# Final norm of a transformer block: where the squares are summed, and how the last tokens of the down projection are grouped

### Which function is being tuned?

```python
x = x + g2[:, None, :] * ((jax.nn.silu(ug) * uv) @ w_down[l])   # w_down: 2816 x 1024
...
return rmsnorm(x, final_g)

def rmsnorm(x, g):
    xf = x.astype(jnp.float32)
    y = xf * lax.rsqrt(jnp.mean(xf * xf, axis=-1, keepdims=True) + EPS)
    return (y * g.astype(jnp.float32)).astype(x.dtype)
```

### Which lines change?

The squares of token blocks 0, 1 and 2 leave ScalarE: GpSimd squares each evicted tile in f32 and adds it to a running sum, the last add of a block writes bf16, and TensorE sums over the features with one matmul per block, placed after tile 17 (blocks 0 and 1) and after tile 25 (block 2). Tokens 1536 to 2047 are handled as two blocks of 256, so the down stage has 24 tiles of 512 columns and 16 of 256; for these 16 ScalarE squares and TensorE sums per tile as before, on 256 columns. The scaling by VectorE is placed after tiles 19 and 20 (eight tiles each, four each after 18 to 21 before), 27, 28, 34 and 35 and after the end; the last scaling is eight tiles of 256 tokens on VectorE alone. Stores follow the same blocks; the load of the last residual input stays where it was in the queue's order. The diff, without the list of semaphores:

```diff
 KEND = NP + 8
 
 
-DTILE = [(m, t) for m in range(8) for t in range(2)] + [(m, t) for t in (2, 3) for m in range(8)]
-
-FIN = {18: [(0, m) for m in range(4)], 19: [(0, m) for m in range(4, 8)], 20: [(1, m) for m in range(4)],
-       21: [(1, m) for m in range(4, 8)], 27: [(2, m) for m in range(4)], 28: [(2, m) for m in range(4, 8)]}
+
+TOK = [(0, 512), (512, 512), (1024, 512), (1536, 256), (1792, 256)]
+DTILE = [(m, t) for m in range(8) for t in range(2)] + [(m, t) for t in (2, 3, 4) for m in range(8)]
+ND = len(DTILE)
+
+FIN = {19: [(0, m) for m in range(8)], 20: [(1, m) for m in range(8)], 27: [(2, m) for m in range(4)],
+       28: [(2, m) for m in range(4, 8)], 34: [(3, m) for m in range(4)], 35: [(3, m) for m in range(4, 8)]}
 
 
 def up_count(n, half):
...
           for m, a in enumerate([TMP + 16384, PB] + [QS + 5632 * i for i in range(5)] + [W0 + 6144])]
     x2b = [alloc("x2b%d" % t, [128, 8, 512], F32, at=a) for t, a in enumerate((HY, VT, CA, HY))]
 
+    fsum = [alloc("fsum%d" % i, [128, 512], F32, at=CA + 16384 + 2048 * i) for i in range(2)]
+    fsq = alloc("fsq", [128, 512], F32, at=CA + 20480)
+    fsb = [alloc("fsb%d" % i, [128, 512], BF16, at=CA + 22528 + 1024 * i) for i in range(2)]
+
     psum = nc.alloc_psum_tensor("psum", [128, 4096], F32)
     psv = psum.rearrange("p (b n) -> p b n", n=512)
     MODB, YB, DB = 3, 4, 5
...
 
     def cols(t):
         return slice(t * 512, (t + 1) * 512)
+
+    def tok(t):
+        return slice(TOK[t][0], sum(TOK[t]))
+
+    def x2t(t, m):
+
+        return x2b[t][:, m, :] if t < 3 else x2b[3][:, m, (t - 3) * 256:(t - 2) * 256]
 
     def xbm(t, m):
         return xb[t][m // 4][:, m % 4, :]
...
         load_x2(0)
         e.wait_ge("gb_mul", 2 * NFC)
         load_x2(2)
-        for t in range(4):
+        for t in range(5):
             if t == 2:
                 e.wait_ge("ov0", 128)
                 load_x2(3)
             for m in range(8):
-                if t < 3:
-                    e.wait_ge("fin_dve", 8 * t + m + 1)
-                elif m in (2, 5):
-                    e.wait_ge("fin_pool", 1 + m // 3)
-                else:
-                    e.wait_ge("fin_dve", 24 + m + 1 - (m + 1) // 3)
-                h.dma_start(out=outT[m * 128:(m + 1) * 128, cols(t)], in_=x2b[t][:, m, :]).then_inc(sem["ov%d" % t], 16)
-        for t in range(4):
+                e.wait_ge("fin_dve", 8 * t + m + 1)
+                h.dma_start(out=outT[m * 128:(m + 1) * 128, tok(t)], in_=x2t(t, m)).then_inc(sem["ov%d" % t], 16)
+        for t in range(5):
             e.wait_ge("ov%d" % t, 128)
 
 
...
                 e.wait_ge("up_mm", 4 * NFC)
                 for m in range(2, 8):
                     load_d(m)
-        for i in range(2):
-            e.wait_ge("fin_act", i + 1)
-            e.wait_ge("rstd", 8)
-            h.tensor_tensor(x2b[3][:, 2 + 3 * i, :], x2b[3][:, 2 + 3 * i, :], rstd2[1][:], ALU.mult).then_inc(sem["fin_pool"], 1)
+
+        n = 0
+        for d in range(24):
+            m, t = DTILE[d]
+            x2, total = x2t(t, m), fsum[t % 2]
+            e.wait_ge("dn_dve", d + 1)
+            if m == 0:
+                if t == 2:
+                    e.wait_ge("dn_sq", 30)
+                h.tensor_tensor(total[:], x2, x2, ALU.mult).then_inc(sem["dn_sq"], 1)
+                n += 1
+            else:
+                e.wait_ge("dn_sq", n)
+                h.tensor_tensor(fsq[:], x2, x2, ALU.mult).then_inc(sem["dn_sq"], 1)
+                e.wait_ge("dn_sq", n + 1)
+                if m == 7 and t == 2:
+                    e.wait_ge("st3_mm", 1)
+                h.tensor_tensor(total[:] if m < 7 else fsb[t % 2][:], total[:], fsq[:], ALU.add).then_inc(sem["dn_sq"], 1)
+                n += 2
 
 
     def pe_program(h, sem):
...
 
         def stats(q):
             if q < 8:
-                m, b = q, STB[3]
+                m, out, sq = q, bank(STB[3]), sq2[q % 4][:]
             else:
-                m, t = DTILE[q - 8]
-                b = 4 + t
+                m, t = DTILE[q + 16]
+                out, sq = bank(4 + t - 3, 256), sq2[q % 4][:, 0:256]
             e.wait_ge("sq_act", q + 1)
-            h.matmul(bank(b), ones_bf[:], sq2[q % 4][:], start=m == 0, stop=m == 7).then_inc(sem["st_mm"], 1)
+            if q == 8:
+                e.wait_ge("rstd_ln", 6)
+            h.matmul(out, ones_bf[:], sq, start=m == 0, stop=m == 7).then_inc(sem["st_mm"], 1)
+
+        def stats3(t):
+
+            e.wait_ge("dn_sq", (29, 30, 45)[t])
+            h.matmul(bank(4 + t), ones_bf[:], fsb[t % 2][:], start=True, stop=True).then_inc(sem["st3_mm"], 1)
 
 
         for k in range(CH0 + 96):
...
             if d >= 4:
                 e.wait_ge("dn_dve", d - 3)
             for kc in range(ka, kb):
-                mm = h.matmul(bank(d % 4), wd[m][:, kc, :], gbuf[kc][:, cols(t)], start=kc == 0, stop=kc == NFC - 1)
+                mm = h.matmul(bank(d % 4, TOK[t][1]), wd[m][:, kc, :], gbuf[kc][:, tok(t)], start=kc == 0, stop=kc == NFC - 1)
             if kb == NFC:
                 mm.then_inc(sem["dn_mm"], 1)
 
...
         for d in range(4):
             down_part(d, NFC - 1, NFC)
         e.wait_ge("up_dve", 8 * NFC)
-        for d in range(4, 32):
+        for d in range(4, ND):
             down_part(d, 0, NFC)
-            for q in range(0 if d == 4 else d - 2, d - 1):
-                stats(8 + q)
-        stats(38)
-        stats(39)
+            if d == 17:
+                stats3(0)
+                stats3(1)
+            elif d == 25:
+                stats3(2)
+            elif d >= 26:
+                stats(d - 18)
+        stats(22)
+        stats(23)
 
 
     def act_program(h, sem):
...
         def square(q, src):
             if q >= 4:
                 e.wait_ge("st_mm", q - 3)
-            h.activation(sq2[q % 4][:], src, AF.Square).then_inc(sem["sq_act"], 1)
+            n = 512 if q < 8 else 256
+            h.activation(sq2[q % 4][:, 0:n], src, AF.Square).then_inc(sem["sq_act"], 1)
 
         def make_rstd(r, b):
+
+            n = 512 if r < 7 else 256
             if 2 <= r < 6:
                 e.wait_ge("nt_stt", 8 * (r - 1))
             elif r >= 6:
                 e.wait_ge("fin_dve", 8 * (r - 5))
-            h.activation(rstd2[r % 2][:], bank(b), AF.Ln, bias=EPS, scale=1.0 / D).then_inc(sem["rstd_ln"], 1)
+            h.activation(rstd2[r % 2][:, 0:n], bank(b, n), AF.Ln, bias=EPS, scale=1.0 / D).then_inc(sem["rstd_ln"], 1)
             e.wait_ge("rstd_ln", r + 1)
-            h.activation(rstd2[r % 2][:], rstd2[r % 2][:], AF.Exp, scale=-0.5).then_inc(sem["rstd"], 1)
+            h.activation(rstd2[r % 2][:, 0:n], rstd2[r % 2][:, 0:n], AF.Exp, scale=-0.5).then_inc(sem["rstd"], 1)
 
         def denom(g):
 
...
             silu(f, 1)
             taps(2 * f + 1, 1)
 
-        for d in range(32):
+        for t in range(2):
+            e.wait_ge("st3_mm", t + 1)
+            make_rstd(4 + t, 4 + t)
+        for d in range(24, ND):
             m, t = DTILE[d]
             e.wait_ge("dn_dve", d + 1)
-            square(8 + d, x2b[t][:, m, :])
-            if d == 17:
-                e.wait_ge("st_mm", 8 + 15)
-                make_rstd(4, 4)
-                e.wait_ge("st_mm", 8 + 16)
-                make_rstd(5, 5)
-            elif d == 26:
-                e.wait_ge("st_mm", 8 + 24)
+            square(d - 16, x2t(t, m))
+            if d == 25:
+                e.wait_ge("st3_mm", 3)
                 make_rstd(6, 6)
-        for m in (2, 5):
-            h.activation(x2b[3][:, m, :], x2b[3][:, m, :], AF.Copy, scale=p_nfg[:, m:m + 1]).then_inc(sem["fin_act"], 1)
-        e.wait_ge("st_mm", 8 + 32)
-        make_rstd(7, 7)
+            elif d == 33:
+                e.wait_ge("st_mm", 16)
+                make_rstd(7, 4)
+        e.wait_ge("st_mm", 24)
+        make_rstd(8, 5)
 
 
     def dve_program(h, sem):
...
 
         def final_norm(t, m):
             e.wait_ge("rstd", 5 + t)
-            h.scalar_tensor_tensor(x2b[t][:, m, :], x2b[t][:, m, :], p_nfg[:, m:m + 1], rstd2[t % 2][:], ALU.mult, ALU.mult).then_inc(sem["fin_dve"], 1)
+            h.scalar_tensor_tensor(x2t(t, m), x2t(t, m), p_nfg[:, m:m + 1], rstd2[t % 2][:, 0:TOK[t][1]], ALU.mult, ALU.mult).then_inc(sem["fin_dve"], 1)
 
         def taps(n, k):
             ci = n % 2 * NFC + n // 2
...
             taps(n, 0)
             taps(n, 1)
 
-        for d in range(32):
+        for d in range(ND):
             m, t = DTILE[d]
-            if t == 0 or t == 3:
+            if t == 0 or t >= 3:
                 e.wait_ge("nt_stt", 8)
-            e.wait_ge("xd%d" % t, 32)
+            e.wait_ge("xd%d" % min(t, 3), 32)
             e.wait_ge("dn_mm", d + 1)
-            h.scalar_tensor_tensor(x2b[t][:, m, :], bank(d % 4), g2m[:, m:m + 1], x2b[t][:, m, :], ALU.mult, ALU.add).then_inc(sem["dn_dve"], 1)
+            h.scalar_tensor_tensor(x2t(t, m), bank(d % 4, TOK[t][1]), g2m[:, m:m + 1], x2t(t, m), ALU.mult, ALU.add).then_inc(sem["dn_dve"], 1)
```

(10 more changed lines are left out.)

### What does the profiler show before the change?

How to read it: one execution, slowest core, us unless ns; L and a number is a source line. 1 busy time by engine, 2 the same in 40 slices (tenths; PEclk the granted TensorE clock), 3 DMA queues, 4 the chain that set the end, 5 groups by cost and what they waited for, 6 DMA issues and landing times.

```text
span 869.1 us, 11893 instructions; the slowest of 8 cores (866.1 to 869.1 us)
## 1 busy us (share of the span) xinstructions
PE 782.4 (90%) x4099; PEld 352.1 (41%) x4099; DVE 522.7 (60%) x616; ACT 427.2 (49%) x519; POOL 254.3 (29%) x193
## 2 busy tenths in 40 slices
PE   0348999999789999699999999999999999999993
PEld 0123444454334444243444444444444444444441
DVE  1538697766544487968777777777777721115233
ACT  1237457777887777457545445454544511112111
POOL 2002003331214354422444453535445250000001
PEclk9999999999999999999999999999999999999997
DMA  8999918977741103469744444444444099004632
GB/s 176 191 238 167 167 20 119 132 106 161 198 45 50 49 2 83 161 132 258 78 43 40 38 37 37 37 38 44 41 38 37 1 105 186 7 1 142 150 97 97
DMA packets 112185, 81.42 MB, mean 94 GB/s; under 512 B 71680, under 2 KB 91520, under 8 KB 112000
## 3 DMA queue, kind: packets, MB, share of 16 engines
q0 software_dynamic: 88608, 37.52, 38.9%
q1 hardware_dynamic: 23520, 43.15, 16.4%
HBM read 101.40 MB, written 16.78 MB: 136 GB/s over the span
## 4 chain that ended last, share of the span: by engine, by line
PE 74%; ACT 7%; issue 6%; DMA 5%; DVE 5%; POOL 2%; another core or an unknown queue 1%; DVEq 0%; ACTq 0%; POOLq 0%
PE psum L687 33%; PE psum L707 15%; PE psum L534 11%; DMA wring<-ada_w 5%; PE psum L623 4%; ACT pbuf L865 3%; PE psum L537 2%; PE psum L609 2%; PE psum L588 2%; PE psum L591 1%; DVE xn L970 1%; PE psum L645 1%; PE psum L516 1%; ACT lr L857 1%; ACT h L881 1%
## 5 line engine op out<-in xcount | busy, mean ns | idle before, releaser
L687 PE MATMUL psum<-h,uring 128*128 128x512 bf16 x1408 | 304.9, 379 | 2.6 <-ACT h L881 1.6
L687 PEld LDWEIGHTS psum<-h,uring 128*128 128x128 bf16 x1408 | 137.4, 98 | 169.7 <-issue 4.7
L707 PE MATMUL psum<-gbuf,wd 128*128 128x512 bf16 x704 | 156.8, 379 | 0.5 <-DVE x2b L1152 0.4
L534 PE MATMUL psum<-hy,wring 128*128 128x512 bf16 x512 | 115.4, 384 | 9.1 <-DMA wring<-w_in 6.9
L457 POOL TENSOR_TENSOR gbuf<-cg,cv 128x1024 bf16<-128x1024 f32 x44 | 103.8, 2361 | 21.2 <-DVE cv L1139 20.6
L707 PEld LDWEIGHTS psum<-gbuf,wd 128*128 128x128 bf16 x704 | 68.7, 98 | 84.0 <-issue 1.4
L914 ACT ACTIVATE cg<-psum,prm 128x1024 f32<-128x1024 f32 x44 | 53.0, 1205 | 91.9 <-PE psum L687 91.9
L1152 DVE SCALAR_TENSOR_TENSOR x2b<-psum,prm,x2b 128x512 f32<-128x512 f32 x32 | 23.7, 750 | 116.1 <-PE psum L707 110.4
L865 ACT ACTIVATE pbuf<-psum 128x1024 bf16<-128x1024 f32 (+3 forms) x112 | 76.8, 703 | 31.0 <-PE psum L591 19.7
L841 ACT ACTIVATE sq<-x2b 128x512 bf16<-128x512 f32 x32 | 20.2, 631 | 134.1 <-DVE x2b L1152 134.0
L447 POOL DMA_DIRECT2D uring<-w_up x44 | 39.7, 904 | 150.1 <-PE psum L687 150.1
(11 more groups left out here) (107 smaller groups left out, 820.8 us busy)
## 6 DMA issues: line engine op xcount, KB each, us to landing
wring<-ada_w POOLq DMA_DIRECT2D x12, 1024.0 KB, 11.7
uring<-w_up POOLq DMA_DIRECT2D x44, 256.0 KB, 5.4
xn<-xT SPq DMA_DIRECT2D x8, 1024.0 KB, 16.6
xb<-xT SPq DMA_DIRECT2D x8, 1024.0 KB, 10.5
x2d<-xb SPq DMA_DIRECT2D x8, 1024.0 KB, 9.7
x2b<-x2d SPq DMA_DIRECT2D x8, 1024.0 KB, 13.1
outT<-x2b SPq DMA_DIRECT2D x32, 256.0 KB, 3.3
wd<-w_down POOLq DMA_DIRECT2D x8, 704.0 KB, 30.7
```

What stands on the lines that cost most here:

```text
L534: mm = h.matmul(bank(i % 3), w[:, kc, mc * 128:(mc + 1) * 128], hy[:, kc, cols(t)], start=kc == 0, stop=kc == 7)
L687: mm = h.matmul(bank(b), uring[n % NU][:, kc, :], h2[:, kc, cols(t)], start=kc == 0, stop=kc == 7)
L707: mm = h.matmul(bank(d % 4), wd[m][:, kc, :], gbuf[kc][:, cols(t)], start=kc == 0, stop=kc == NFC - 1)
```

### How fast was the old version?

| | us |
|---|---|
| median of 3 runs | 871.95 |
| the profiled execution: its time | 870.87 |
| the profiled execution: its span (slowest core) | 869.1 |
| TensorE busy | 782.4 (90% of the span) |
| VectorE / ScalarE / GpSimd busy | 522.7 / 427.2 / 254.3 |
| share of the chain of waits: up projection (line 687) / down projection (line 707) | 33% / 15% |
| mean of one weight load of the down stage | 98 ns |

### What happened to the run time?

About level: a run takes 0.32% less time than it did.

The changed kernel takes 868.62 us (median of 11 runs) where the kernel before takes 870.97 us on the same chip (median of 11). The ratio is 0.9968, with a 95% interval of 0.9954 to 0.9981: 2.8 us less. That is inside the predicted range, within 2%, on the forecast side, and smaller than the forecast 5.1 us. Some executions on both sides were disturbed, and the ratio leaves them out, so it differs a little from the ratio of the two medians.

What follows compares the result with a forecast made beforehand. The prediction took TensorE to bound the down stage. From 871.95 us it took 4.6 us for sums and 4.0 us for the end, added 3.5 us for waits, and got 866.8 us, range 862.5 to 871.5.

Steps and rivals of the forecast that it cites:

- The sums on TensorE: Down stage: 3 sums of 512 columns and 16 of 256 replace 32 at 0.22 us each, taking 4.6 us off.
- A 256-column matmul at half of a 512-column one: Last block's half tiles: matmul time halves, as the mean weight load of 98 ns still fits under it, with little room.
- The forecast's rival: Half tiles: weight load paces 352 matmuls 30 ns slower each, 10.6 us, waits kept, giving 877 us; no separate chance given.
- The end: Behind the last matmul: shorter eviction-to-scaling steps (1.2 us) and eight half scalings on VectorE alone, together another 4 us off.
- GpSimd slows VectorE's scaling by 2.1 us for two operations: Middle of the down stage: two GpSimd operations per tile slow scaling; sixteen scalings end some 17 us after tile 19, not 13.
- Packing the scalings behind two tiles as part of the cause: Middle: sixteen scalings packed behind tiles 19 and 20, beside GpSimd, end later and delay the last residual's load queued behind them.
- The load lands about 30 us after tile 19: Last residual's load needs 12.5 us; TensorE reaches the sum behind tile 26 after 26 to 28 us and must wait.
- the forecast's second wait: Behind tile 25: GpSimd's sum of block 2 may be a little late; included in the 3.5 us charged for waits.
- 3.5 us charged for these waits: Middle of the down stage: 3.5 us added for TensorE's waits for the last residual's load and GpSimd's sum of block 2.
- One number for eight cores: Whole kernel: the forecast gave a single time, 866.8 us, with no separate figures by core.

### Why was the prediction right in its mechanism and too hopeful by 2 us?

The main cause of the small gain is this: TensorE now waits for the load of the last block's residual, and runs at half clock behind the wait. Two stretches of the profile show it on the median of the eight cores: the stage (from the first matmul of the down projection to the end of its last) and the end (from there to the end of the span). The change takes a net 3.7 us of work off TensorE's stage (4.5 us of sums, less 0.8 us that the split into half tiles adds) and 6.1 us off the end, and it loses 5.6 us in the stage: 3.3 us of waits for the load and for GpSimd's last sum, 1.6 us of half clock behind them, and 0.7 us besides, part of which is another wait at the start of the stage. Moving only that load ahead of block 1's stores took the wait for it away on all eight cores and brought the stage from 160.8 to 156.3 us, and the ratio to the kernel before from 0.9968 to 0.9928 (intervals 0.9954 to 0.9981 and 0.9904 to 0.9953, each against the kernel before in its own series).

How the room for the load went shows in when TensorE has finished tile 26, behind which it needs the square of tile 24, the first tile of the last block, and how long before that this square was ready (us, by core; negative is a wait). The first column is of cores that did not wait at the start of the stage; for the whole change it holds 0.6 us of waiting for GpSimd's sum:

```
                                   tile 26 done, us into     square ready before that
                                   the stage                 median (lowest-highest)
before                                  134.1                  6.7  (5.8 to 7.6)
GpSimd squares alone                    129.5                  3.8  (2.7 to 5.3)
split of the last block alone           127.0                  1.7  (-2.2 to 2.4)
whole change                            123.3                 -2.4  (-4.7 to -1.3)
whole change, load moved                123.3                  4.4  (3.5 to 4.7)
```

The sums taken off and the three half tiles each bring the need nearer, by 4.6 and 7.1 us, while the load goes out at nearly the same time. Either half alone keeps most cores clear of a wait; together they stop every core.

- **The sums on TensorE, forecast at 4.6 us less.** Right. With GpSimd's squares alone the stage fell from 158.9 to 154.4 us on cores without a wait, and the kernel to 0.9959 of before. For the whole change the stage gains less, 3.7 us: its sums shrink by 4.3 us there (those behind the last tile belong to the end), the half tiles cost 0.4 us (next point), and 0.2 us are left over.
- **A 256-column matmul at half of a 512-column one.** Nearly right: a tile of 22 takes 2.40 us, half of the old one is 2.38, with a mean weight load of 99 ns. The forecast's rival, 30 ns more for each from the weight load, did not come. The Trainium skill ("TensorE: Matmul & The Clock Gate", "Wait — 56ns, not 53.3ns?") puts a warm matmul at N / 2.4 GHz plus about 2.5 ns, an estimate of 109.2 ns for 256 columns; the trace agrees, 2.40 us / 22 = 109 ns. With the last block split and nothing else changed, cores without a wait had a stage 0.8 us longer than before, of which this is 16 x 0.025 = 0.4 us and 14 half sums in the stage in place of 6 full ones are another 0.2.
- **The end, forecast at 4.0 us less.** Right in its two terms and one term short, which made it 2.1 us too small. Eviction to scaling fell by 1.45 us (forecast 1.2) and the scaling by 2.9 us (forecast 2.9). Left out was the way of the last stores: eight stores of 256 KB landed a median of 3.6 us after issue, eight of 128 KB 1.9 us, and from the last scaling to the end of the span it was 2.9 us in place of 4.7 on the median core (2.8 and 5.6 on the slowest). On the median core the end fell from 15.0 to 8.9 us.
- **GpSimd slows VectorE's scaling by 2.1 us for two operations.** Nearly right: eight scalings took 7.18 us, and 5.38 with GpSimd's square and add cut to 8 columns beside them, or without GpSimd, so 1.8 us. The sixteenth was done 15.6 us after tile 19's eviction began (forecast 17). The Trainium skill ("SBUF — State Buffer", "Who interferes with whom") says that a VectorE instruction with two SBUF inputs contends with a GpSimd instruction that reads SBUF. The traces agree: the scalings, with both inputs in SBUF, are slowed, and the evictions, with one input in PSUM, take 0.75 us either way.
- **Packing the scalings behind two tiles as part of the cause.** Wrong. With the scalings in fours behind tiles 18 to 21 the load went out 113.5 us into the stage, not earlier than the 112.7 of the change, and the ratio was 0.9960. The 1.8 us are paid per tile wherever the scalings stand (four took 4.5 us in place of 2.7).
- **The load lands about 30 us after tile 19, and TensorE, 26 to 28 us after it, waits behind tile 26.** Right. On the slowest core the load's tile was evicted 29.2 us after tile 19's eviction began, TensorE was done with tile 26 after 27.1 us and stood for 3.4 us; 0.6 us went to GpSimd's sum of block 2 behind tile 25, the forecast's second wait.
- **3.5 us charged for these waits.** The size of the waits was right: 2.7 us for the load and 0.6 us for the sum on the median core. The step that failed is that the sum charged nothing else. Behind the wait for the load the granted clock fell to 0.50 on six of eight cores, which cost them 1.3 to 2.2 us, 1.6 us on the median of all eight. On four cores TensorE also waited 0.8 to 2.2 us for GpSimd's last two gate products, 19 us into the stage, against at most 0.2 us before. Together the stage lost 5.6 us: 160.8 less the 155.2 that the 4.5 us off and the 0.8 us on would leave. With GpSimd's work beside the scalings cut to 8 columns, the two cores that waited neither for the gate products nor for the load had 155.1.
- **One number for eight cores.** This too was missing. Before, the stage is the same on all cores within 0.4 us, since TensorE waits for no load there. Now it runs from 159.7 to 163.3 us. The median core gained 4.2 us in stage and end in the profile, while the metric, the slowest core of each run, gained 2.8 us. In the executions behind the ratio the slowest core lies 3.1 us above the median core with the change and 2.0 us with the kernel before (in the series of the experiments), so most of this gap is the spread. With the load moved the median core lies 9.5 us below that of the kernel before in the same series and the metric only 6.3: what still spreads the cores there is the wait for the gate products, up to 2.7 us.

That the total came out only 2.3 us off is partly luck: the end was 2.1 us better than forecast, and this paid for part of the half clock, of the wait at the start and of the spread.

What makes the same 2 MB take 10 us on one core and 15 on another, with the last block split and nothing else changed, is open. The stores beside it are part of it: moved ahead of block 1's stores the load took 8.8 to 9.9 us on every core. Open too is why the gate products came later in the changed kernels than in the one profile of the kernel before.

### What carries over to other kernels?

When the last work is cut into smaller pieces to shorten the end, list what the first small piece waits for, and when it is needed now. A load queued behind unrelated stores is the first thing to move; here that one line was worth about as much as the change itself (6.3 us less than before against 2.8). Before a wait is put down to the edit, look at which one it is on every core: two of the longest stages here had no wait for the load at all. Do not count on a GpSimd operation being free beside VectorE: find out which VectorE instructions read two operands from SBUF, and what waits for the last of them.

### What did the runs show of the hardware that was not expected?

- **A short wait can halve TensorE's clock.** On the slowest core TensorE had one sum, the 22 matmuls of tile 26 and then nothing for 3.4 us; behind this the granted clock read 0.50 and tile 27 took 3.56 us in place of 2.40. On core 4, idle for 5.0 us, it took 4.58 us; on core 0, idle for 2.6 us, 3.74 us; on core 1, idle for 1.95 us, 3.92 us; on core 7, idle for 2.7 us, 2.42 us. So a wait costs up to 2.2 us more than it lasts, and not always, and its length alone does not tell which. The Trainium skill ("TensorE: Matmul & The Clock Gate", Part 1) describes a gate that gives TensorE 1.2 or 2.4 GHz; the trace agrees in the two levels, 0.50 and 1.00.
- **The contention works both ways.** With GpSimd's square and add cut to 8 columns for two tiles, its tiny square once lasted as long as VectorE's whole row of scalings. Core 4's timeline:

```profile
794.37 0.51 POOL L515 TENSOR_TENSOR fsq<-x2b 128x8 f32<-128x8 f32 x1 [2.30 <-DVE x2b L1191]
...
800.33 5.15 POOL L515 TENSOR_TENSOR fsq<-x2b 128x8 f32<-128x8 f32 x1 [4.78 <-DVE x2b L1191]
```

  The same operation took 0.51 us beside the first row of scalings and 5.15 us beside the second; it ended at 805.48 us, the row (5.38 us) at 805.42. So small GpSimd work is not always quick work there. What decides between the two is not shown.
- **Stores released faster took longer to land.** The last store of block 0 landed 3.5 to 7.6 us after its issue, by core, with only the last block split (median 5.2), where a scaling releases 256 KB every 0.66 us; in the whole change the median was 4.7 us, and with GpSimd's squares alone, where four scalings take 4.5 us and the next four come a tile later, 2.6 us (2.4 to 3.7). The load of the last residual must wait for this landing: it went out 0.5 us after the sixteenth scaling on every core of the whole change, and up to 2.5 us after it with only the split.
